# An earlier turn to the scatter in a mixture-of-experts block, with more tiles behind it

### What does this kernel compute?

```python
v1, i1 = lax.top_k(s1, PEER_TOPK)
v2, i2 = lax.top_k(s2, PEER_TOPK)
cand = (v1[..., :, None] + v2[..., None, :]).reshape(T, PEER_HEADS, PEER_TOPK * PEER_TOPK)
vs, j = lax.top_k(cand, PEER_TOPK)
e = (i1 picked by j // 16) * PEER_NKEYS + (i2 picked by j % 16)
g = jax.nn.softmax(vs, axis=-1)
act = jax.nn.gelu(jnp.einsum('td,tkd->tk', xb, u[eb]))
out = jnp.einsum('tk,tkd->td', gb * act, v[eb])
```

### What does the change do?

The turn comes at tile 31, the scatter runs beside tiles 32 to 55, and eight tiles (56 to 63) follow it. The two halves of `partial_modulation(11)` move from the loop's pairs 1 and 2 to behind the splits of the fourth and fifth tile behind the scatter steps; the load of its data is issued earlier. Ten picks are done on VectorE behind the splits of the last four of these ten tiles. The gather no longer waits for the first weighing. The picks of the loop are dealt anew, 246 instead of 256.

```diff
-AT_GELU = 8
+AT_GELU = 7
-PICKS_AT = ((0, 0, 1, 1) + tuple(4 + c % 2 for c in range(PER, PER * AT_GELU))
-            + tuple(4 + (c % 2 or c in (34, 46)) for c in range(PER * AT_GELU, PER * LOOPS)))
+EARLY_PICKS = (0, 0, 0, 0, 0, 0, 2, 2, 3, 3)
+PICKS_AT = ((2, 3, 4, 4) + tuple(4 + (c % 8 in (1, 4, 7)) for c in range(PER, PER * AT_GELU))
+            + tuple(4 for c in range(PER * AT_GELU, PER * LOOPS)))
...
-T_TURN, T_RANK, T_SCATTER, T_STORE = 35, 36, STEPS, 4
+T_TURN, T_RANK, T_SCATTER, T_STORE = 31, 32, STEPS, 8
@@ SyncE
             load_u(0, T_RANK + T_SCATTER + 1)
+            sp.wait_ge(s_scmm, 4 + SD // 4)
+            sp.dma_start(late_ada[1], ada_w[11]).then_inc(s_late[1], 16)
             store_part(NST - 1, 1)
...
             store_early(0, T_RANK + T_SCATTER + 3)
-            sp.wait_ge(s_scmm, 4 + SD // 4)
-            sp.dma_start(late_ada[1], ada_w[11]).then_inc(s_late[1], 16)
+            for c in range(T_RANK + T_SCATTER + 4, T_EARLY):
+                load_u(0, c)
+                store_early(0, c)
@@ GpSimd
             pool.wait_ge(s_stage[0], 16 * (PARTS * DENSE + 1))
-            pool.wait_ge(s_w, 1)
             for n in range(2):
                 fetch(n)
@@ VectorE, prepare(c)
                 lo_w(c + 1)
-                if c in (1, 2):
-                    partial_modulation(11, range((c - 1) * KD // 2, c * KD // 2))
@@ VectorE, behind the scatter, for the tiles c = split + n
                     ve.memset(picked[:, :], 0.0).then_inc(s_zacc, 1)
+                if n in (3, 4):
+                    partial_modulation(11, range((n - 3) * KD // 2, (n - 2) * KD // 2))
+                picks(EARLY_PICKS[n])
```

More of the change, by code:

```diff
@@ L111 @@
 PARTS = len(STORE_PARTS)
-assert sum(PICKS_AT[:PER * AT_GELU]) == PICKS and sum(PICKS_AT) == 2 * PICKS
+assert sum(EARLY_PICKS + PICKS_AT[:PER * AT_GELU]) == PICKS and sum(EARLY_PICKS + PICKS_AT) == 2 * PICKS
 BANKS_RANK = (7, 1)
```

### Where does the old version spend its time?

How to read it: one execution, slowest core, us unless ns; L and a number is a source line. 1 busy time by engine, 2 the same in 40 slices (tenths; PEclk the granted TensorE clock), 3 DMA queues, 4 the chain that set the end, 5 groups by cost and what they waited for, 6 DMA issues and landing times.

```text
span 1414.6 us, 20701 instructions
## 1 busy us (share of the span) xinstructions
PE 1393.9 (99%) x7477; PEld 1227.7 (87%) x7477; DVE 1207.4 (85%) x2017; ACT 598.0 (42%) x710; POOL 588.2 (42%) x406
## 2 busy tenths in 40 slices
PE   7999999999999999999999999999999999999998
PEld 6775588899999999988888888888888888888896
DVE  7898999999975999747888888888898888888888
ACT  3571373344336888734333333333333333333332
POOL 0100136669763000002455455554466556664604
PEclk7999999999999999999999999999999999999999
DMA  9934450025656799998999999999999999999961
GB/s 380 341 119 179 149 197 1 1 98 163 216 199 241 245 291 300 284 372 325 381 352 367 363 363 375 356 374 364 349 374 375 375 356 375 372 358 380 355 249 61
DMA packets 159711, 402.35 MB, mean 284 GB/s; under 512 B 11648, under 2 KB 79360, under 8 KB 156704
## 3 DMA queue, kind: packets, MB, share of 16 engines
q1 hardware_dynamic: 121072, 262.17, 52.4%
q0 software_dynamic: 38288, 139.08, 25.9%
q10 hardware_dynamic: 288, 0.29, 0.1%
HBM read 359.56 MB, written 41.94 MB: 284 GB/s over the span
## 4 chain that ended last, share of the span: by engine, by line
PE 93%; DVE 3%; ACT 1%; DMA 1%; issue 1%; POOL 0%; DVEq 0%; ACTq 0%
PE bank L1060 28%; PE bank L1062 27%; PE bank L1061 27%; PE bank L1149 4%; PE bank L1304 2%; PE bank L1306 2%; PE bank L1234 1%; DMA wbuf<-w_in_dram 1%; PE bank L1031 1%; PE bank L1123 1%; PE bank L1238 0%; DMA cst<-consts_dram 0%; DVE arena L1595 0%; POOL h_nat L694 0%; DVE u_lo L1494 0%
## 5 line engine op out<-in xcount | busy, mean ns | idle before, releaser
L1060 PE MATMUL bank<-h_lo,u_hi 128*128 128x384 f32 (+1 forms) x1276 | 442.9, 347 | 1.8 <-DVE h_lo L1487 1.7
L1062 PE MATMUL bank<-h_hi,u_hi 128*128 128x384 f32 (+1 forms) x1276 | 437.7, 343 | 0.0
L1061 PE MATMUL bank<-h_hi,u_lo 128*128 128x384 f32 (+1 forms) x1276 | 437.2, 343 | 0.0
L1062 PE MATMUL bank<-v_hi,w_hi 128*128 128x512 f32 x744 | 290.7, 391 | 0.0
L1061 PE MATMUL bank<-v_hi,w_lo 128*128 128x512 f32 x744 | 290.5, 390 | 0.0
L1060 PE MATMUL bank<-v_lo,w_hi 128*128 128x512 f32 x744 | 289.5, 389 | 0.3 <-DVE w_lo L1864 0.3
L1060 PEld LDWEIGHTS bank<-h_lo,u_hi 128*128 128x128 f32 x1276 | 239.7, 188 | 14.3 <-issue 2.3
L1061 PEld LDWEIGHTS bank<-h_hi,u_lo 128*128 128x128 f32 x1276 | 239.8, 188 | 10.7 <-issue 0.7
L944 ACT ACTIVATE v_hi<-v_raw 128x2048 fp32r<-128x2048 f32 x62 | 118.9, 1918 | 305.1 <-PE bank L1062 295.8
L1062 PEld LDWEIGHTS bank<-h_hi,u_hi 128*128 128x128 f32 x1276 | 239.6, 188 | 8.5
L1858 DVE TENSOR_TENSOR v_lo<-v_raw,v_hi 128x2048 fp32r<-128x2048 f32 x62 | 142.7, 2301 | 106.3 <-ACT v_hi L944 104.0
(11 more groups left out here) (275 smaller groups left out, 1788.3 us busy)
## 6 DMA issues: line engine op xcount, KB each, us to landing
u_raw<-ut_dram SPq DMA_DIRECT2D x128, 512.0 KB, 6.0
v_raw<-v_dram SPq DMA_DIRECT2D x64, 1024.0 KB, 7.3
gate_in<-gates_dram SPq DMA_DIRECT2D x64, 384.0 KB, 7.3
wbuf<-ada_w_dram SPq DMA_DIRECT2D x6, 2048.0 KB, 10.5
early_dram<-arena SPq DMA_DIRECT2D x64, 192.0 KB, 2.3
gates_dram<-wbuf SPq DMA_DIRECT2D x12, 1024.0 KB, 7.2
gates_dram<-arena SPq DMA_DIRECT2D x12, 1024.0 KB, 7.4
w_raw<-early_dram SPq DMA_DIRECT2D x64, 192.0 KB, 5.5
```

What stands on the lines that cost most here:

```text
L1060: pe.matmul(out, a_hi, b_lo, start=(k == 0), stop=False)
L1061: pe.matmul(out, a_lo, b_hi, start=False, stop=False)
L1062: return pe.matmul(out, a_hi, b_hi, start=False, stop=(k == n - 1))
```

### How fast was the old version?

| | |
|---|---|
| time, median of 3 | 1417.06 us (1416.33 to 1417.43) |
| span of the profiled execution | 1414.6 us |
| TensorE busy | 1393.9 us, 99% |
| VectorE busy | 1207.4 us, 85% |
| TensorE busy, 456 to 588 us (scatter) | 132.0 of 132.0 us |
| TensorE busy, 588 to 640 us | 49.88 of 52.0 us |
| DMA engines' busy share, 588 to 640 us | 1.00, 349 GB/s |
| successive `u_hi` of tiles behind the scatter start at | 592.71, 596.87, 601.03 us |
| one pick on VectorE (L1877) | 1216 ns |

### Faster or slower?

Run time went up by 1.7%.

With the change the kernel takes 1441.8 us (median of 4 runs, 1440.4 to 1444.9) against 1417.2 us before: the ratio is 1.0173, with a 95% interval of 1.0161 to 1.0186. It is slower by 24.6 us, two and a half times the 9.9 us that were forecast, and outside the range. The spans of the two profiled executions differ by 1438.6 - 1414.6 = 24.0 us.

What follows compares the result with a forecast made beforehand. TensorE was taken to bound the kernel where the change acts; 1417.1 + 9 (stall for modulation data) + 2.6 (picks) = 1428.7, set to 1427 us allowing for a quicker landing, range 1419 to 1432.

Steps and rivals of the forecast that it cites:

- TensorE bounds the place, and four tiles only change sides of the scatter: Around the scatter: TensorE's work total stays, four tiles of 4.16 us move behind it, at most about 2 us won.
- The 2 MB of modulation data leave at 588, land at 600 and stall TensorE some 9 us: Behind the scatter: the last modulation sums await this load ahead of tile 60's split; a stall of some 9 us.
- the 1.7 us from the start of the split to TensorE's need: At tile 60 behind the scatter: split place 593.6, TensorE wanting it about 1.7 us after that, at 595.3.
- Three picks ahead of the first pair cost 2.6 us: At the first value pair: three VectorE picks of 1.2 us between last split and `v_lo` delay it about 2.6 us.
- the sum: Scatter to first pair: 1417.1 + 9 for the modulation data + 2.6 for the picks = 1428.7 us.
- Order or volume?: Rival causes behind the scatter, posed for the experiments: SyncE's issue order (192 KB store behind large transfers) or added transfers; no chance given.

### Why was the prediction wrong?

The direction was right and the size was not: 1427 us was forecast, at most 1432, and the kernel took 1441.8.

**The main cause is the transfers put into a stretch whose DMA engines were full.** With the earlier turn and the eight tiles alone the kernel took 1418.0 us, ratio 1.0001 (0.9992 to 1.0011). With the 2 MB modulation load issued behind the scatter and used only in the loop, 1424.8 us. With the sums behind the scatter as well, 1425.6 us. With the rows of six picks (0.5 MB each) gathered there too, and the loop's picks dealt anew, 1433.2 us. With ten picks done there, and the rows that these let in, 1441.8 us. The three steps that add transfers cost 6.8, 7.6 and 8.6 us, in a stretch in which the DMA engines' share was already 1.00 before the change; the one that adds only work on VectorE cost 0.8 us. These prices hold for this order of steps, as one wait can hide another. The last step is not transfers alone either: 4.1 of the 7.7 us by which its two profiled executions differ fall at the first value pair, which stands behind three of the picks on VectorE. TensorE's work stayed the same throughout.

**"TensorE bounds the place, and four tiles only change sides of the scatter": right.** The earlier turn and the eight tiles alone changed nothing that can be measured, and the wait of 1.8 us for `h_nat` kept its place.

**"The 2 MB of modulation data leave at 588, land at 600 and stall TensorE some 9 us": right in kind, too large.** They left at 587.4 and landed after 10.2 us, at 597.6 and not 600. TensorE wanted tile 60 at 597.7 and not 595.3: the scatter ended 1.2 us later than the shift gave, and the 1.7 us from the start of the split to TensorE's need were a misreading, as the kernel before starts that tile's matmuls at 612.95, 2.8 us after the split at 610.16. So TensorE waited 4.2 us, and 6.6 us with the stretch at half clock behind it. The load alone, with no engine waiting for it, cost about as much (6.8 us), by way of SyncE.

**"Three picks ahead of the first pair cost 2.6 us": right for the wait.** TensorE's wait at the first pair grew from 0.3 to 2.8 us; with the half clock behind it the first pair lost 4.1 us.

**The step that failed: SyncE's issues and landings were taken over from the kernel before, and the picks were priced as VectorE time only.** Three of the ten picks were counted, as instructions of 1.2 us, and the rows that the picks gather, 0.5 MB for each, were put at nothing. GpSimd issued 15 of these gathers between 575 and 640 us, against 2 before; they moved 6.9 MB and not 1.05, and SyncE's queue fell from 21.4 to 16.1 MB. SyncE issues in program order and was held 10.2 us at one issue and 11.2 us at a later one (3.9 and 6.8 us with the earlier turn and the eight tiles alone). Behind the second stood the store of tile 59; it landed 11.2 us after its issue, ScalarE could not reuse that buffer for the gelu of tile 61, and TensorE waited 10.2 us. With the half clock that is 12.0 of the 24.0 us by which the profiles differ, and no term of the sum stood for it. The Trainium skill, page "DMA: Bandwidth & Descriptors", section "Queues, rings and completion order", says that each DMA engine takes turns between the queues that have work for it. By that rule added gathers slow a sync queue although the two share no semaphore, and the trace agrees: the shares went from 96.4% and 4.7% to 70.4% and 28.4%.

**A second term was missing: the clock.** After each of the waits of 4.2, 10.2 and 2.8 us TensorE resumed at a granted clock of 0.50, 1.2 GHz, with matmuls of 384 columns 0.32 us apart and not 0.17. The profiled executions differ by 24.0 us, of which 22.8 arose from the scatter's end on. The waits explain 16.9 of them (17.2 less the 0.3 of before) and the half clock, by subtraction, the other 5.9. The Trainium skill, page "TensorE: Matmul & The Clock Gate", section "Part 1: The HAM clock gate", gives these two levels and names idleness as what brings the lower one. The trace agrees, as from the scatter's end on TensorE works at 0.50 only behind one of these three waits.

**Order or volume? Both together.** Moving the stores of tiles 59 to 61 ahead of the large transfers in the changed kernel removed the store wait and gave 1433.0 us, 8.8 us back. Without the added transfers the same reordering was worth nothing (1417.3 against 1418.0 us, each with ratio 1.0001). So the late store costs only where the transfers are added, and there the order gives most of its 12.0 us back. What then stayed were the waits for the split behind the modulation data (5.8 us) and at the first pair behind the picks (3.9 us). One issue of SyncE still took 14.7 us, too, but TensorE never waited for the `u` tile behind it. No run has the 2 MB load alone with the stores ahead, so whether it would then cost anything is open.

**What the gathers cost with.** It is not that their packets are small: from 575 to 640 us in the changed kernel they were 1899 packets for 6.94 MB, 3.7 KB each, and those of SyncE's queue 12112 for 16.06 MB, 1.3 KB each, and a megabyte took about the same share of the DMA engines in both (4.1% and 4.4%). How much of the price is their bytes, how much their turn among SyncE's transfers, and how much the picks' time on VectorE is not settled beyond that first pair; no run gathered the rows without picks or a new deal of the picks.

**Nothing came back in the loop.** Ten picks and a 2 MB load fewer there left three pairs at 37.16 us in both kernels: TensorE was never waiting in it, though the DMA engines' rate fell from 366 to 352 GB/s between 700 and 1290 us.

### What carries over to other kernels?

Before work is moved into a stretch that looks idle on the engines, add up the bytes that it brings beside those already there: where the DMA share is 1.00, an added transfer can be paid by a later one that somebody waits for, even if nobody waits for the added one (6.8 us here). In a queue that issues in order, look for small stores that free a buffer and stand behind large loads; the one here cost nothing while no later tile reused the buffer, and nothing with four more tiles behind it either, until added transfers made it late. Price every new stall of TensorE with the slower clock that follows it; here 16.9 us of waiting cost 22.8.

### What was not expected of the hardware?

An issue instruction of SyncE, often 0.4 us and up to 6.6 us in this stretch of the kernel before, took 10.2, 11.2 and 14.7 us where several transfers of 1 to 2 MB were under way, and it waited for no semaphore that the profile shows. One unused 2 MB load lengthened such an issue from 3.9 to 9.6 us; 2.1 MB at the 350 GB/s of this stretch would take 6.0 us (an estimate), so the hold grew by about the time to move what was added. A store of 192 KB landed 11.2 us after its issue with the gathers beside it, and 4.0 us with the earlier turn and the eight tiles alone.

The clock can fall after a shorter wait too. In the profiled execution of the kernel with the earlier turn and the eight tiles alone the wait for `h_nat` was 1.8 us, as before the change, yet the granted clock from 588 to 590 us was 0.50, and two starts of ScalarE's `u_hi` around it lie 9.63 us apart against 8.04. In the kernel before and in the changed kernel the same wait of 1.8 us left the clock at 1.00. So the length of the wait alone did not decide it.
